# DeltaNet inverse by 32x32 diagonal blocks with 32x32 matmuls, and three smaller edits, in a hybrid encoder layer

## What was changed

The inverse is formed for each of the two 32x32 diagonal blocks of a chunk (5 levels on `BLOCK = 32`), and a last level joins them. So a head has four 32x32 matmuls where it had two of 64x64, with both operands on the partitions of their block; at the last level the result goes to the partitions of the other block (`q ^ 1`). The columns of the strict part are stored with the own block first. Element-wise steps on the levels shrink from 256 (or 512) to 128 (or 256) elements a partition; the last level gets two scalings into `y_whole` and two scaled additions on DVE, and POOL makes no `nm` for it. `decs` is written as eight matmuls of 128 columns instead of one of 256. `dec` and `mn` fill two PSUM banks, and the waits inside them (`tiles_apart`) go; `dec` takes 8 (or 16) 32x32-output matmuls a pair of heads, and DVE more, smaller multiplications. The identity constant is loaded after `xt[0]` instead of after all of `xt`, `hown` stands behind the last `x`, and the first three weight splits stand later.

```diff
@@ walk_order @@
-    order = [("xn", 0), ("xn", 1), ("x", 0), ("xn", 2), ("x", 1), ("hown",), ("xn", 3), ("x", 2), ("xn", 4), ("x", 3), ("x", 4), ("hkey",)]
+    order = [("xn", 0), ("xn", 1), ("x", 0), ("xn", 2), ("x", 1), ("xn", 3), ("x", 2), ("xn", 4), ("x", 3), ("x", 4), ("hown",), ("hkey",)]
...
-FIRST_SPLITS = [ORDER.index(("x", t)) for t in (2, 3, 4)]
+FIRST_SPLITS = [ORDER.index(st) for st in (("x", 3), ("x", 4), ("hkey",))]
...
-           "mqT": 1, "mkT": 2, "mscore": 2, "mtrans": 2, "mout": 1, "decs": 1, "dec": 1, "levw": 1, "levy": 1, "uw": 1, "mn": 1,
+           "mqT": 1, "mkT": 2, "mscore": 2, "mtrans": 2, "mout": 1, "decs": 1, "dec": 2, "levw": 1, "levy": 1, "uw": 1, "mn": 2,
@@ sync @@
+            sync.dma_start(cst[:, 0:ident], W["consts"][:, 0:ident]).then_inc(ident_in, 16)
             for t in range(1, XT):
                 sync.dma_start(xt[:, t, :], W["xs"][t]).then_inc(x_in[t], 16)
-            sync.dma_start(cst[:, 0:ident], W["consts"][:, 0:ident]).then_inc(ident_in, 16)
@@ tensor: decs @@
-                mm(bank[:, 0:HB * CHUNK], slot_mask("after", s), dec[:, b, 0].rearrange("p h c -> p (h c)"), start=True, stop=True).then_inc(d_full, 1)
+                for d in range(2):
+                    for q in range(4):
+                        last = mm(out_[rows_of_block(q), :, d, :], slot_mask("after", s)[:, rows_of_block(q)], sums[:, :, (d + q) % 2, :], start=True, stop=True)
@@ tensor: dec @@
-                        last = mm(bank[64 * hf:64 * hf + 64, i * CHUNK:(i + 1) * CHUNK], keys, keys, start=True, stop=True)
...
+                for pair in range(2):
+                    for with_q in range(2 if s < 2 else 1):
+                        for d in range(2):
+                            for q in range(4):
+                                for p in range(2):
+                                    r, c = slice(64 * p, 64 * p + 64), 2 * hb + pair
+                                    o = 256 * with_q + 64 * pair + BLOCK * d
+                                    near = q if d == 0 else q ^ 1
+                                    other = qT[r, c, rows_of_block(near)] if with_q else kT[r, c, t, rows_of_block(near)]
+                                    last = mm(banks[p][rows_of_block(q), o:o + BLOCK], kT[r, c, t, rows_of_block(q)], other, start=True, stop=True)
@@ tensor: levw @@
-                    for hf in range(2):
-                        r = slice(64 * hf, 64 * hf + 64)
-                        rhs = const("ident64", r) if l == 0 else yx[r, b, 1, i, :]
-                        last = mm(bank[r, i * CHUNK:(i + 1) * CHUNK], nm[r, b, l % 2, i, :], rhs, start=True, stop=True)
+                    for q in range(4):
+                        r = rows_of_block(q)
+                        to = rows_of_block(q ^ 1) if l == LEVELS - 1 else r
+                        rhs = const("ident32", r) if l == 0 else x_[r, i, :]
+                        last = mm(bank[to, i * BLOCK:(i + 1) * BLOCK], n[r, i, :], rhs, start=True, stop=True)
@@ tensor: levy @@
-                    for hf in range(2):
-                        r = slice(64 * hf, 64 * hf + 64)
-                        last = mm(bank[r, i * CHUNK:(i + 1) * CHUNK], wx[r, b, i, :], yx[r, b, 0, i, :], start=True, stop=True)
-                        if l < LEVELS - 1:
-                            last = mm(bank[r, 256 + i * CHUNK:256 + (i + 1) * CHUNK], yx[r, b, 0, i, :], wx[r, b, i, :], start=True, stop=True)
+                    for q in range(4):
+                        r = rows_of_block(q)
+                        to = rows_of_block(q ^ 1) if l == LEVELS - 1 else r
+                        last = mm(bank[to, i * BLOCK:(i + 1) * BLOCK], w[r, i, :], y[r, i, :], start=True, stop=True)
+                    if l < LEVELS - 1:
+                        for q in range(4):
+                            r = rows_of_block(q)
+                            last = mm(bank[r, (HB + i) * BLOCK:(HB + i + 1) * BLOCK], y[r, i, :], w[r, i, :], start=True, stop=True)
@@ tensor: mn @@
-                    if hf == 0:
-                        tiles_apart(last)
+                                last = mm(banks[hf][q, o:o + 64], lhs, rhs, start=True, stop=True)
@@ DVE: last level @@
+                        for k in range(2):
+                            ins = v.tensor_scalar(y_whole(b)[:, :, BLOCK * k:BLOCK * k + BLOCK], y, const("block", cols=(k, k + 1)), None, ALU.mult)
...
+                        for k in range(2):
+                            part = y_whole(b)[:, :, BLOCK * k:BLOCK * k + BLOCK]
+                            ins = v.scalar_tensor_tensor(part, change, const("block", cols=(2 + k, 3 + k)), part, ALU.mult, ALU.add)
```

More of the change, by code:

```diff
@@ L39 @@
 LEVELS = 6
+BLOCK = 32
 OWN = SEQ // CORES
@@ L107, in core_constants @@
     parts = {"ident": np.eye(P), "exchange": np.pad(np.eye(T)[::-1], ((0, P - T), (0, 0)))}
-    upto, after, incl, strict = [], [], [], []
+    upto, after, incl, strict, swapped = [], [], [], [], []
+    within_block = within % BLOCK
+    own_first = np.where((within[:, None] >= BLOCK), (c64[None] + BLOCK) % CHUNK, c64[None])
     use = np.zeros((2, P, SLOTS))
@@ L114, in core_constants @@
         incl.append(np.where(back, within[:, None] >= c64[None], within[:, None] <= c64[None]))
-        strict.append(np.where(back, within[:, None] > c64[None], within[:, None] < c64[None]))
+        strict.append(np.where(back, within[:, None] > own_first, within[:, None] < own_first))
+        if s < 2:
+            swapped.append(np.where(back, within[:, None] >= own_first, within[:, None] <= own_first))
         for h in range(2):
@@ L132, in core_constants @@
     parts["valid"] = ((own >= 0) & (own < SEQ))[:, None]
-    parts["pairs"] = np.concatenate([((within[:, None] >> l) ^ (c64[None] >> l)) == 1 for l in range(LEVELS)], 1)
+    c32 = np.arange(BLOCK)
+    parts["pairs"] = np.concatenate([((within_block[:, None] >> l) ^ (c32[None] >> l)) == 1 for l in range(LEVELS - 1)], 1)
+    parts["ident32"] = within_block[:, None] == c32[None]
+    even = (within < BLOCK)[:, None]
+    parts["block"] = np.concatenate([even, 1 - even, even - 1.0, -1.0 * even], 1)
     parts["ident64"] = within[:, None] == c64[None]
@@ L573, in const, with rows_of_block, n_parts, y_and_x @@
             return cst[rows, c0 + lo:c0 + hi]
+        def rows_of_block(q):
+            return slice(BLOCK * q, BLOCK * q + BLOCK)
+        def n_parts(b):
+            return nn[:, b].rearrange("p h c -> p (h c)").rearrange("p (d h c) -> p d h c", d=2, h=HB)
+        def y_and_x(b):
+            return yx[:, b, 0].rearrange("p h c -> p (h c)").rearrange("p (a h c) -> p a h c", a=2, h=HB)
+        def n_level(b, l):
+            return n_parts(b)[:, 1] if l == LEVELS - 1 else nm[:, b, l % 2].rearrange("p h c -> p (h c)")[:, 0:HB * BLOCK].rearrange("p (h c) -> p h c", h=HB)
+        def w_of(b):
+            return wx[:, b].rearrange("p h c -> p (h c)")[:, 0:HB * BLOCK].rearrange("p (h c) -> p h c", h=HB)
+        def y_whole(b):
+            return yx[:, b, 1]
         def slot_mask(name, s):
@@ L579, in pair_mask @@
         def pair_mask(l):
-            return const("pairs", cols=(CHUNK * l, CHUNK * l + CHUNK))
+            return const("pairs", cols=(BLOCK * l, BLOCK * l + BLOCK))
         def param(name, i=0, n=1, rows=slice(0, P)):
@@ L608, in encoder_layer @@
         SIG = {"g_full": g_full, "unit_used": unit_used}
+        NM_NTH = {st: i for i, st in enumerate(st for st in ORDER if st[0] == "levw" and st[3] < LEVELS - 1)}
+        SPREAD_NTH = {st[1:3]: i for i, st in enumerate(st for st in ORDER if st[0] == "levw" and st[3] == LEVELS - 1)}
         ROOTS = {st: i for i, st in enumerate(st for st in ORDER if st[0] in ("xn", "mxn", "dnnorm", "anorm", "mqnorm", "osum", "x2norm") or st == ("mknorm", 1))}
@@ L891, in decs @@
                 pe.wait_ge(b_made, u + 1)
-                mm(bank[:, 0:HB * CHUNK], slot_mask("after", s), dec[:, b, 0].rearrange("p h c -> p (h c)"), start=True, stop=True).then_inc(d_full, 1)
+                out_ = bank[:, 0:HB * CHUNK].rearrange("p (h d c) -> p h d c", h=HB, d=2)
+                sums = dec[:, b, 0].rearrange("p h (d c) -> p h d c", d=2)
+                for d in range(2):
+                    for q in range(4):
+                        last = mm(out_[rows_of_block(q), :, d, :], slot_mask("after", s)[:, rows_of_block(q)], sums[:, :, (d + q) % 2, :], start=True, stop=True)
+                last.then_inc(d_full, 1)
             def dec_(s, hb):
                 f, t = D_FIRST[st], slot_tile(s)
-                bank = d_claim(f)
+                banks = [d_claim(f + p) for p in range(2)]
                 if of_nth(st) == 0:
@@ L902, in dec_ @@
                     evacuated(D_FIRST[("qT",)])
-                for i in (0, 2, 1, 3):
-                    if i == 1:
-                        tiles_apart(last)
-                    h = HB * hb + i
-                    r = slice(64 * (h % 2), 64 * (h % 2) + 64)
-                    for hf in range(2):
```

(103 more changed lines are left out.)

26 lines of the change are left out of this document (15 added, 11 removed).

## What the kernel has to compute

```python
def gated_delta_rule(q, k, v, g, beta):
    ...
    gc = jnp.cumsum(g, axis=-1)
    lower = jnp.asarray(np.tril(np.ones((C, C), bool)))          # C = 64
    strict = jnp.asarray(np.tril(np.ones((C, C), bool), -1))
    decay = jnp.exp(jnp.where(lower, gc[..., :, None] - gc[..., None, :], -jnp.inf))
    kb = k * beta[..., None]
    L = jnp.where(strict, jnp.einsum('bhncd,bhnmd->bhncm', kb, k) * decay, 0.0)
    A = L + jnp.eye(C, dtype=f32)
    rhs = jnp.concatenate([v * beta[..., None], kb * jnp.exp(gc)[..., None]], axis=-1)
    sol = lax.linalg.triangular_solve(A, rhs, left_side=True, lower=True, unit_diagonal=True)
    u, w = sol[..., :dv], sol[..., dv:]
    qk = jnp.einsum('bhncd,bhnmd->bhncm', q, k) * decay
    ...
    def step(state, inp):
        qi, ki, ui, wi, qki, gl = inp
        v_new = ui - jnp.einsum('bhcd,bhde->bhce', wi, state)
        o = jnp.einsum('bhcd,bhde->bhce', qi, state) + jnp.einsum('bhcm,bhme->bhce', qki, v_new)
        state = state * jnp.exp(gl)[..., None, None] + jnp.einsum('bhcd,bhce->bhde', ki, v_new)
        return state, o
```

## The kernel as it stood

| what | value |
|---|---|
| median of 3 runs (lowest to highest) | 590.01 us (588.41 to 590.42) |
| the profiled execution | 589.55 us |
| its span on the slowest core | 587.8 us |
| spans of the eight cores | 578.2 to 587.8 us |
| PE busy, share of the span | 511.9 us, 87%, 6128 matmul instructions |
| PE weight loads | 383.5 us, 65% |
| DVE / ACT / POOL busy | 370.2 / 254.3 / 203.5 us |
| `levw` matmuls (L930), 64x64 | 1152 instructions, 36.1 + 8.4 us busy |
| `levy` matmuls (L941, L943), 64x64 | 1728 instructions, about 225 ns each, overlapping |
| DVE `w_lo` (L1512) | 53 of the main form, 72.0 us, 1359 ns each |
| POOL `nm` (L2030), 128x256 | 72, 57.8 us, 803 ns each |
| chain that ended last | PE 63%, DVE 17%, issue 8%, ACT 7%, DMA 3% |

### Its profile

How to read it: one execution, slowest core, us unless ns; L and a number is a source line. 1 busy time by engine, 2 the same in 40 slices (tenths; PEclk the granted TensorE clock), 3 DMA queues, 4 the chain that set the end, 5 groups by cost and what they waited for, 6 DMA issues and landing times.

```text
span 587.8 us, 14564 instructions; the slowest of 8 cores (578.2 to 587.8 us)
## 1 busy us (share of the span) xinstructions
PE 511.9 (87%) x6128; PEld 383.5 (65%) x6128; DVE 370.2 (63%) x641; ACT 254.3 (43%) x460; POOL 203.5 (35%) x216
## 2 busy tenths in 40 slices
PE   0599999968997999998799996999998678798997
PEld 0489999966875887776566874667775344454542
DVE  2647985373254667634477465776599668899950
ACT  3625854363354233352243233433535344766740
POOL 0130000335036617518626413711304306376500
PEclk9879997585697999998898997999999779799999
DMA  8942222220232121242122121644768659699993
GB/s 218 321 147 74 72 88 86 79 71 1 72 110 99 49 89 57 75 120 72 38 74 74 38 74 32 219 147 146 252 204 285 188 185 282 229 325 323 333 330 112
DMA packets 23734, 85.11 MB, mean 145 GB/s; under 512 B 2649, under 2 KB 3569, under 8 KB 23541
## 3 DMA queue, kind: packets, MB, share of 16 engines
q1 hardware_dynamic: 23669, 84.18, 43.7%
HBM read 83.63 MB, written 0.27 MB: 143 GB/s over the span
## 4 chain that ended last, share of the span: by engine, by line
PE 63%; DVE 17%; issue 8%; ACT 7%; DMA 3%; POOL 2%; SPq 0%; DVEq 0%; ACTq 0%; POOLq 0%
PE g_bank L863 13%; PE g_bank L841 12%; PE d_bank L930 6%; PE d_bank L941 5%; PE g_bank L852 5%; PE d_bank L943 4%; PE g_bank L801 3%; DVE w_lo L1512 3%; PE d_bank L791 2%; DMA cst<-in_consts 2%; DVE w_lo_late L1512 2%; PE d_bank L784 2%; ACT w_hi L1258 2%; PE d_bank L964 1%; DVE w_lo_more L1512 1%
## 5 line engine op out<-in xcount | busy, mean ns | idle before, releaser
L1512 DVE TENSOR_TENSOR w_lo<-raw,w_hi 128x1024 fp32r<-128x1024 f32 x53 | 72.0, 1359 | 69.1 <-ACT w_hi L1258 69.0
L2030 POOL TENSOR_TENSOR nm<-nn,cst 128x256 f32<-128x256 f32 x72 | 57.8, 803 | 61.3 <-PE d_bank L930 27.0
L1258 ACT CAST w_hi<-raw 128x1024 fp32r<-128x1024 f32 x53 | 55.2, 1043 | 44.9 <-PE g_bank L863 23.1
L941 PEld LDWEIGHTS d_bank<-yx,wx 64*64 64x64 f32 x960 | 51.6, 135 | 11.2 <-issue 10.4
L941 PE MATMUL d_bank<-yx,wx 64*64 64x64 f32 x960 | 56.6, 225 | 0.2 <-DVE yx L1787 0.2
L1794 DVE TENSOR_TENSOR yx<-yx,d_bank 128x512 f32<-128x512 f32 (+1 forms) x60 | 36.5, 630 | 26.6 <-PE d_bank L943 20.5
L943 PE MATMUL d_bank<-wx,yx 64*64 64x64 f32 x768 | 48.6, 222 | 0.0
L943 PEld LDWEIGHTS d_bank<-wx,yx 64*64 64x64 f32 x768 | 45.7, 139 | 0.0
L930 PEld LDWEIGHTS d_bank<-yx,nm 64*64 64x64 f32 x960 | 31.6, 137 | 20.5 <-issue 18.4
L930 PE MATMUL d_bank<-yx,nm 64*64 64x64 f32 x960 | 36.1, 224 | 9.4 <-issue 5.4
L841 PE MATMUL g_bank<-hT_hi,w_hi 128*128 128x274 f32 (+1 forms) x160 | 40.1, 317 | 1.3 <-DVE hT_lo L1563 1.3
(11 more groups left out here) (401 smaller groups left out, 1312.2 us busy)
## 6 DMA issues: line engine op xcount, KB each, us to landing
raw<-in_stream SPq DMA_DIRECT2D x77, 512.0 KB, 3.5
raw_more<-in_stream SPq DMA_DIRECT2D x27, 512.0 KB, 6.5
raw_late<-in_stream SPq DMA_DIRECT2D x25, 512.0 KB, 6.1
raw_chain<-in_stream SPq DMA_DIRECT2D x15, 512.0 KB, 6.8
xt<-in_xs SPq DMA_DIRECT2D x5, 512.0 KB, 9.8
cst<-in_consts SPq DMA_DIRECT2D x1, 1776.5 KB, 20.1
mx<-in_mem SPq DMA_DIRECT2D x1, 1024.0 KB, 4.8
bias<-bias_rows SPq DMA_DIRECT2D x1, 664.1 KB
```

The lines of the kernel that those rows point to most:

```text
L941: last = mm(bank[r, i * CHUNK:(i + 1) * CHUNK], wx[r, b, i, :], yx[r, b, 0, i, :], start=True, stop=True)
L1258: copy(hi_of(u), raw_of(u)).then_inc(hi_made, 1)
L1512: v.tensor_tensor(lo_of(u), raw_of(u), hi_of(u).bitcast(F), ALU.subtract).then_inc(lo_made, 1)
L2030: say(g_.tensor_tensor(nm[:, b, l % 2], nn[:, b], four(pair_mask(l)), ALU.mult), nm_made)
```

## On the chip

Slower: a run takes 2.4% more time than it did.

The changed kernel took 603.64 us (601.05 to 605.24, 4 runs) against 589.66 us (588.41 to 590.42, 4 runs) before: a ratio of 1.0235, with a 95% interval of 1.0194 to 1.0276. It is slower by 14 us, where 559 us had been forecast. In some launches of a kernel the cores of one die show a lower granted clock and the time is some per cent longer; such launches are left out of the times and ratios given here. The profiled execution of after took 603.27 us, with a span of 600.4 us on core 6, the slowest.

A forecast was written before the change was run, and what follows sets the result against it. The prediction took PE as the bound from about 180 to 430 us. It summed 590 - 34 (level matmuls) - 4 (waits) - 5 (start) + 12 (lane latency) = 559 us, with a range of 532 to 592 us.

The forecast's parts named there:

- That the level matmuls would be spaced by 10 to 11 ns and save 34 us of PE: In `levy` and `levw`, 5760 quarter-size instructions near 10 to 11 ns take 60 us of PE instead of 94.
- That this saving would reach the end: From about 180 to 430 us PE is the bound, so the 34 us saved in the levels shorten the launch.
- The rival named, a floor of 27 ns for each small matmul and 643 us: Levels: 5760 matmuls at about 27 ns take 156 us instead of 94, about 643 us in all; chance of slower 0.16.
- Waits inside the key products and transitions, 4 us less: In `dec` and `mn`, the waits inside them go, saving some 4 us.
- The start, 5 us less: Before the projection, part of the ACT and DVE work on five tiles moves ahead of the identity's arrival: 5 us less.
- Latency of the lane, 12 us back: Between shorter level steps, ACT copies and DVE subtractions behind 1.36 us weight splits are less covered: about 12 us come back.

## Afterwards

### Why the prediction was wrong

The main cause: TensorE ran out of instructions. The change nearly doubles the matmuls in the stretch of the DeltaNet steps (from 4374 to 8063, each with its weight load, between the first and the last level on one core) and runs those of the levels at 10 to 11 ns each instead of 32 to 34 ns. At 10 ns a block of 256 instructions, 128 loads and 128 matmuls, lasts 1.3 us, and the instruction queue delivers one in 3.3 to 3.5 us at best. PE stood still at one fixed place in every 256 instructions 32 times a core, for 42.6 us, where before it never did, and each of these stalls ended 1.2 to 1.6 us after a packet of instructions had landed. With the level matmuls joined by pairs of heads, which halves their number but keeps the small tiles, the columns and the element-wise work (and leaves out the weights of every second head), these stalls were 12.3 us and the kernel took 559.0 us instead of 603.6 us. That this equals the forecast is chance: it has stalls that the forecast lacked and less work than it counted.

Point by point:

- **That the level matmuls would be spaced by 10 to 11 ns and save 34 us of PE: right.** A `levy` of two units went from 2.05 to 1.28 us and a `levw` of two units from 1.08 to 0.72 us. Over 24 full and 6 half-sized `levy` pairs and 36 `levw` pairs that is 18.5 + 2.4 + 13 = 34 us.
- **That this saving would reach the end: wrong, and this is the step that failed.** The sum priced an instruction by how fast PE can run it and left out how fast instructions come. Idle time under "issue" rose from 5.3 to 43.5 us a core.
- **What the sum lacked too: the clock.** In the stretch of the levels the time at 1.2 GHz went from 24.3 to 52.5 us. A projection matmul of 104 columns is spaced by 214 ns there instead of 111 ns, consecutive 32x32 ones of the levels by 13 to 14 instead of 8 to 9 ns (means of the changed kernel's rows), so 28 us more cost up to 14 us. It fell back to 29.1 us once most stalls were gone, small tiles or not. So the stalls most likely caused it; no run here held the stalls and changed the clock alone. Idle time is not all that sets it: with the 64x64 level matmuls of the kernel before cut in two by columns, PE idled for 7.6 us in this stretch and still had 34.6 us at 1.2 GHz.
- **These three nearly close the balance.** For the mean core: idle +34 us, clock up to +14 us, and work -34 us in the levels and -3 us in the transitions give about +11 us, and the stretch grew from 267.4 to 279.8 us. On the core that became the slowest the time at the low clock rose more (27.3 to 64.9 us), and its stretch grew by 20 us.
- **The rival named, a floor of 27 ns for each small matmul and 643 us: wrong as put.** Bursts run at 10 ns. But the supply of blocks, 3.5 us for 128 matmuls with their loads, is 27 ns a matmul on average, and projections between the bursts (some 270 ns an instruction) leave time for fetches to catch up. That is why the loss was 14 us and not 53: the rival's 27 ns met the average rate by coincidence, since it stood for a floor of each matmul and not for the supply of instructions.
- **Waits inside the key products and transitions, 4 us less: about right for the transitions**, 2.40 us for two units before (214.59 to 216.99 us) and 1.6 us after without what it waits for between and inside them (202.58 to 205.24 us, less 0.66 and 0.42 us), 3 us over four pairs. The key products, in four times the instructions, gained nothing (1.51 and 1.3 us for two units) and met 14.0 us of stalls; with large matmuls for the key products and the gates' sums put back in the changed kernel these went and it took 585.7 us.
- **The start, 5 us less: mechanism right, size a little high.** The first projection matmul came 5.9 us sooner (mean of eight cores), and alone these edits brought 588.5 to 584.7 us, 4 us, since the stage behind it then ran at a lower clock (0.94 instead of 0.98 between 40 and 100 us).
- **Latency of the lane, 12 us back: not in this form.** Idle time of PE between the levels that isn't "issue" was 13.5 us before and about 10 us after. With the stalls mostly gone (heads in pairs) it was 21 us, 7.5 us more than before, so the effect is real; that the stalls covered it in the changed kernel is likely and not shown.

### What to carry to other kernels

Cutting a matmul into smaller concurrent ones multiplies instructions while it shortens them; multiply both out. Count PE's instructions in a burst, loads included, divide by 256, and multiply by the best spacing of the instruction queue's packets (3.5 us here): where a burst of a block or more runs faster than that, the saving turns into idle time at block ends, and that idle time may lower the clock too. Do this for each burst and not for the whole stretch: the 8063 matmuls of after with their loads are 63 blocks, 220 us at 3.5 us each, and seem to fit into 280 us, yet PE stalled for 42.6 us. The paired heads show that more moving columns for each weight load keep the gain; but they use one head's weights for two, so this form is open only where the operands allow it.

### What the runs showed of the hardware

- A fetch stall of PE stands at one fixed place in every 256 instructions (32 a core in after, 25 with large key products, 9 with heads in pairs, none before), lasts up to 4.6 us, and has no entry but "issue" in the profile. Instruction packets start no closer than 3.3 to 3.5 us apart in all six kernels, though a packet takes 1.0 us; what fills the rest was not found, but in after 1.2 to 1.6 us of it lie between the landing and the next instruction.
- The number of instruction packets landed, less the number of blocks used, takes only two neighbouring values over the 50 to 80 blocks of a core, in all six kernels: slack before a burst stores up at most one block for it.
- In 64x64 tiles on two row groups the spacing of float32 matmul instructions with their loads did not depend on the columns: 32 ns with 64 columns, 30 ns with 32. In 32x32 tiles on four row groups it was 10 ns with 32 columns and 16 ns with 64.
- In the Trainium skill, the page "TensorEngine Tiling (Array Packing)", section "Instruction Overhead", gives about 60 cycles of overhead for each matmul. The bursts here, at 10 ns or 24 cycles of 2.4 GHz, go below that when four row groups take turns.
